# Plain fp32 for the first half's value and gate chunks, and a different set of weight slots

### Which function is being tuned?

```python
D_MODEL, SEQ, FFN_DIM = 2048, 512, 5632          # float32 throughout
h = rmsnorm(x, norm1_g)
u = h @ w_in                                     # 2048 x 5120: value | gate | q | k | v
a_out = conformer_conv_group(u[..., :2 * CONV_CH], ...)   # GLU(value, gate), 31 taps, LayerNorm, swish
b_out = dilated_attention_group(u[..., 2 * CONV_CH:], ...) # 8 heads of 128, bias = slope * distance + log count
mixed = concatenate([a_out, b_out], axis=-1)
x = x + mixed @ w_out                            # 2048 x 2048
x = x + conv_ffn(rmsnorm(x, norm2_g), w_up, ..., w_down)   # 2048 x 11264 and 5632 x 2048
```

### What was edited?

`is_plain` now covers the value and gate chunks of both halves, where it was only the second half: chunks 16 to 23 are no longer split, and `tokens_read`, which leaves plain chunks out, lets the eight slots over `h_high` and `h_low` go after the last k or q chunk of their rows. The constants are cut in two: the distance and log-count tables have a buffer of their own, fetched later, behind a wait for the squares and the token remainders, and a slot (`S_TABLES`) lies over that buffer and `q_rows`, free from unit 56. `S_EXTRA`, used once, becomes `S_PLAIN` over `h_plain`, used for good from unit 64. `S_PROBS_END` is gone. So 18 slots are used for good where there were 17, and one is used once where there were two.

```diff
-K_DIST = K_ID + P
-K_LOGN = K_DIST + S
-K_MEAN = K_LOGN + S
+K_MEAN = K_ID + P
...
-K_ALL = K_SUM + QROWS
+K_KEPT = K_SUM + QROWS
+K_DIST = K_KEPT
+K_LOGN = K_DIST + S
+K_ALL = K_LOGN + S
...
-S_KEYS, S_MIXED, S_PROBS, S_PROBS_END, S_CONV = range(S_TOKENS + 8, S_TOKENS + 13)
-
-S_EXTRA, S_SPARE = S_CONV + 1, S_CONV + 2
+S_KEYS, S_MIXED, S_PROBS, S_PLAIN, S_TABLES, S_CONV = range(S_TOKENS + 8, S_TOKENS + 14)
+
+S_SPARE = S_CONV + 1
 SLOTS = S_SPARE + 1
 
-FREED = {S_KEYS: 52, S_MIXED: 59, S_PROBS: 2 * C_OUT - 4, S_PROBS_END: 2 * C_OUT - 4, S_CONV: 2 * C_OUT - 7,
-         S_EXTRA: 2 * C_MIX, S_SPARE: 2 * C_MIX + 1}
+FREED = {S_KEYS: 52, S_MIXED: 59, S_PROBS: 2 * C_OUT - 4, S_CONV: 2 * C_OUT - 7,
+         S_TABLES: 56, S_PLAIN: 2 * C_MIX, S_SPARE: 2 * C_MIX + 1}
 
 def is_plain(chunk):
 
-    return chunk[0] in ("value", "gate") and chunk[1] == 1 or chunk[0] == "v"
+    return chunk[0] in ("value", "gate", "v")
...
-        if slot in (S_EXTRA, S_SPARE):
+        if slot == S_SPARE:
             del free[slot]
             continue
...
-        con, o = place("constants", [P, K_ALL], F32, o)
+        con, o = place("constants", [P, K_KEPT], F32, o)
...
+        place_slot(S_TABLES, o)
+        last_x_raw = place("x_raw3", [P, 4, S], F32, o)[0]
+        tables, o = place("score_tables", [P, 2 * S], F32, o)
+        q_rows, o = place("q_rows", [P, C], F32, o)
...
-        extra_at = o = r + 4 * KEYS * KC * HB * QROWS
-        h_plain, o = place("h_plain", [P, DT, GROWS], F32, o)
-        e = place_slot(S_PROBS_END, place_slot(S_PROBS, r))
+        e = place_slot(S_PROBS, r)
...
+        h_plain, e = place("h_plain", [P, DT, GROWS], F32, o)
+        o = max(e, place_slot(S_PLAIN, o))
...
-                elif slot == S_EXTRA:
+                elif slot == S_TABLES:
+
+                    sp.wait_ge(bias_ready, HEADS)
+                    sp.wait_ge(q_turned, 2)
+                elif slot == S_PLAIN:
 
                     sp.wait_ge(unit_done, 2 * C_MIX)
...
-            sp.dma_start(con[:], consts).then_inc(const_in, 16)
+            sp.dma_start(con[:], consts[:, 0:K_KEPT]).then_inc(const_in, 16)
+
+            sp.wait_ge(x_squared, DT // 2)
+            sp.wait_ge(h_low_ready, DT)
+            sp.dma_start(tables[:], consts[:, K_KEPT:]).then_inc(tables_in, 16)
             sp.dma_start(par[:, P_G2:], params[:, P_G2:]).then_inc(params_in, 16)
...
-                v.scalar_tensor_tensor(out=bias[0:QROWS, :], in0=con[0:QROWS, K_DIST:K_DIST + S], scalar=SLOPES[e],
-                                       in1=con[0:QROWS, K_LOGN:K_LOGN + S], op0=ALU.mult, op1=ALU.add
+                if e == 0:
+                    dve.wait_ge(tables_in, 16)
+                v.scalar_tensor_tensor(out=bias[0:QROWS, :], in0=tables[0:QROWS, 0:S], scalar=SLOPES[e],
+                                       in1=tables[0:QROWS, S:2 * S], op0=ALU.mult, op1=ALU.add
                                        ).then_inc(bias_ready, 1)
```

More of the change, by code:

```diff
@@ L288, in hybrid_encoder_layer @@
         square_out, e = place("square_out", [P, NCOL], F32, e)
-        o = max(o, e)
+        assert e <= o
+        h_plain, e = place("h_plain", [P, DT, GROWS], F32, o)
+        o = max(e, place_slot(S_PLAIN, o))
         r = o
-        x_raw.append(place("x_raw3", [P, 4, S], F32, r)[0])
-        q_rows, o = place("q_rows", [P, C], F32, r)
-        q_high, o = place("q_high", [P, HEADS, QROWS], F32R, o)
+        x_raw.append(last_x_raw)
+        q_high, o = place("q_high", [P, HEADS, QROWS], F32R, r)
         q_low, o = place("q_low", [P, HEADS, QROWS], F32R, o)
-        mix_high, e = place("mix_high", [P, DT, QROWS], F32R, place_slot(S_EXTRA, extra_at))
-        attn_rows = [place("attn_rows0", [P, NCOL], F32, e)[0]]
-        assert e + 4 * NCOL <= o
+        mix_high, o = place("mix_high", [P, DT, QROWS], F32R, r)
+        first_attn_rows, o = place("attn_rows0", [P, NCOL], F32, o)
+        attn_rows = [first_attn_rows]
         hid, e = place("hidden_parts", [P, 2, KC, 2 * ROWS], F32R, r)
@@ L354, in flat_tiles @@
             return t.rearrange("p (t n) -> p t n", n=ROWS)
-        gain_in, params_in, const_in, res_in = sem("gain_in"), sem("params_in"), sem("const_in"), sem("res_in")
+        gain_in, params_in, const_in, tables_in, res_in = (sem(n) for n in (
+            "gain_in", "params_in", "const_in", "tables_in", "res_in"))
         x_in = [sem(f"x_in{k}") for k in range(DT // 2)]
@@ L490, in fetch @@
                     sp.wait_ge(k_turned, HEADS)
-                elif slot in (S_PROBS, S_PROBS_END):
+                elif slot == S_PROBS:
                     sp.wait_ge(unit_done, 2 * (C_OUT - 3) + 2)
```

### What did one profiled run look like?

How to read it: one execution, slowest core, us unless ns; L and a number is a source line. 1 busy time by engine, 2 the same in 40 slices (tenths; PEclk the granted TensorE clock), 3 DMA queues, 4 the chain that set the end, 5 groups by cost and what they waited for, 6 DMA issues and landing times.

```text
span 684.0 us, 8561 instructions; the slowest of 8 cores (679.2 to 684.0 us)
## 1 busy us (share of the span) xinstructions
PE 644.8 (94%) x3046; PEld 428.7 (63%) x3046; DVE 557.3 (81%) x826; ACT 542.9 (79%) x891; POOL 0.2 (0%) x4
## 2 busy tenths in 40 slices
PE   7999999999998999999989999999998988889877
PEld 4877768764497996555556666666555545445544
DVE  4795964586789438899899999999987979887986
ACT  4876574676799767799989999999878778788885
POOL 0000000000000000000000000000000000000000
PEclk9999999999999999999999999999999999999999
DMA  8985573199999999999999999999999999999992
GB/s 238 335 283 185 185 245 124 66 306 342 341 341 338 330 332 339 317 338 340 337 347 335 335 327 342 341 342 342 334 341 339 338 344 343 336 331 340 344 333 77
DMA packets 29959, 208.10 MB, mean 304 GB/s; under 512 B 3483, under 2 KB 3483, under 8 KB 5531
## 3 DMA queue, kind: packets, MB, share of 16 engines
q1 hardware_dynamic: 29917, 207.56, 90.3%
HBM read 207.02 MB, written 0.52 MB: 303 GB/s over the span
## 4 chain that ended last, share of the span: by engine, by line
PE 41%; DMA 31%; DVE 15%; ACT 9%; issue 3%; SPq 0%; ACTq 0%
DMA w_raw<-w_up_dram 25%; DVE w_low L867 11%; PE acc L1176 6%; PE acc L1178 6%; PE acc L1177 6%; DMA w_raw<-w_down_dram 5%; ACT w_high L556 4%; PE acc L1336 4%; PE side L1176 3%; PE side L1178 3%; PE side L1177 3%; PE side L1387 3%; ACT tap_products L556 2%; PE acc L1419 2%; ACT up_conv L556 1%
## 5 line engine op out<-in xcount | busy, mean ns | idle before, releaser
L867 DVE TENSOR_TENSOR w_low<-w_raw,w_high 128x1024 fp32r<-128x1024 f32 x344 | 405.4, 1220 | 71.5 <-ACT w_high L556 69.1
L556 ACT ACTIVATE w_high<-w_raw 128x1024 fp32r<-128x1024 f32 x344 | 352.1, 1062 | 81.2 <-PE acc L1178 32.9
L1176 PE MATMUL side<-w_high,h_high 128*66 128x512 f32 (+1 forms) x416 | 166.1, 399 | 9.7 <-DVE w_low L867 9.5
L1177 PE MATMUL side<-w_low,h_high 128*66 128x512 f32 (+1 forms) x416 | 163.7, 393 | 0.0
L1178 PE MATMUL side<-w_high,h_low 128*66 128x512 f32 (+1 forms) x416 | 163.6, 393 | 0.0
L1176 PEld LDWEIGHTS side<-w_high,h_high 128*66 128x66 f32 (+1 forms) x416 | 57.5, 138 | 57.5 <-DVE w_low L867 25.1
L1419 PE MATMUL acc<-w_high,hidden_parts 128*128 128x512 f32 x176 | 74.2, 422 | 12.3 <-DVE w_low L867 12.1
L1178 PEld LDWEIGHTS side<-w_high,h_low 128*66 128x66 f32 (+1 forms) x416 | 57.5, 138 | 38.7
L1177 PEld LDWEIGHTS side<-w_low,h_high 128*66 128x66 f32 (+1 forms) x416 | 57.7, 139 | 33.1
L1419 PE MATMUL acc<-w_low,hidden_parts 128*128 128x512 f32 x176 | 69.2, 393 | 0.0
L1419 PEld LDWEIGHTS acc<-w_high,hidden_parts 128*128 128x128 f32 x176 | 33.0, 188 | 33.7 <-DVE w_low L867 26.2
(11 more groups left out here) (148 smaller groups left out, 683.7 us busy)
## 6 DMA issues: line engine op xcount, KB each, us to landing
w_raw<-w_up_dram SPq DMA_DIRECT2D x88, 1024.0 KB, 31.7
w_raw<-w_down_dram SPq DMA_DIRECT2D x43, 1024.0 KB, 32.9
w_raw<-w_in_dram SPq DMA_DIRECT2D x39, 1024.0 KB, 13.2
w_raw<-w_out_dram SPq DMA_DIRECT2D x16, 1024.0 KB, 22.1
x_raw<-x_t_dram SPq DMA_DIRECT2D x8, 512.0 KB, 14.6
w_raw<-x_tok_dram SPq DMA_DIRECT2D x4, 1024.0 KB, 26.7
w_raw<-w_in_dram SPq DMA_DIRECT2D x2, 512.0 KB, 7.4
w_raw<-w_down_dram SPq DMA_DIRECT2D x2, 512.0 KB, 28.2
```

The source lines that it names most:

```text
L556: return nc.scalar.activation(*args, **kwargs)
L867: v.tensor_tensor(w_low[:, n % SPLITS, :], raw(u // 2)[:, HALF * half:HALF * (half + 1)], w_high[:, n % SPLITS, :].bitcast(F32), ALU.subtr ...
L1176: mm(bank, high(j), wh, start=first and j == 0, stop=False)
L1177: mm(bank, high(j), wl, start=False, stop=False)
```

### How fast was the old version?

| | |
|---|---|
| time, median of 3 runs | 684.83 us |
| the profiled execution, its own time | 685.77 us |
| its span, slowest core | 684.0 us (cores 679.2 to 684.0) |
| TensorE (PE) busy | 644.8 us, 94% |
| VectorE (DVE) busy | 557.3 us, 81% |
| ScalarE (ACT) busy | 542.9 us, 79% |
| DMA moved | 208.10 MB, mean 304 GB/s |
| chain that ended last, by engine | PE 41%, DMA 31%, DVE 15%, ACT 9%, issue 3% |

### What happened to the run time?

Run time stayed within half a per cent, up by 0.35%.

The kernel after takes 687.56 us against 684.57 us before (medians of six runs each); the ratio is 1.0035 with a 95% interval of 1.0021 to 1.0048. It is slower by 2.4 us by the ratio and by 3.0 us by the medians. The forecast was 680 us.

A forecast was written before the change was run, and what follows sets the result against it. It took TensorE as the limit around the change and DMA as the limit at the end: 6 to 7 us plus 3 us less 5.4 us leaves about 4 to 5 us, so 684.8 - 4.5 = 680 us, range 670 to 688.

The forecast's parts named there:

- TensorE's extra time: First half's value and gate: eight chunks in plain fp32 at 3.43 us instead of 2.76, 5.4 us more, without TensorE slack.
- The idle DMA time is filled early: At 100 to 140 us: up to 8 MB can land in 27 us of idle DMA time, as eight slots free earlier.
- most of it is lost again at full slots: Mixing stage: it takes chunks slowly, so an earlier stream runs into full slots and not all the filled time survives.
- 4 to 5 us are left: End of the kernel: net gain of the DMA stream after the TensorE delay, about 4 to 5 us.
- The end is set by DMA: Near the end: the chain of waits is single long DMA pieces from 450.39 us, so the stream's gain is the kernel's.
- About two chunks (6 to 7 us) behind its slots: Mixing stage, W_out fetches: the stream was estimated about two chunks, 6 to 7 us, short of its full slots.
- The extra slot gives one chunk (3 us): Mixing stage: the added slot was to give the stream one more chunk, 3 us.
- the case in which the mixing stage caps the stream and the delay passes through: Mixing stage: stream capped completely, slots free 5.4 us later, whole delay reaches the end, 690 us; no separate chance given.

### Why was the prediction wrong?

**The main cause.** The first half's value and gate chunks take TensorE longer in plain fp32 than in the split form, and TensorE, busy throughout that stretch, could not hide it: the last v matmuls start at 255.50 us instead of 250.05. With those chunks alone put back into the split form the kernel took 684.93 us (ratio 1.0000); with only the plain form put into the kernel before it took 687.96 us (1.0050); with 5.1 us of the plain matmuls left out and all else kept, 683.24 us (0.9971). The weight stream, which sets the end, could not stay ahead of the delay, because it was at full slots when the delay reached it. In the kernel after most of the loss is then paid in one wait of SyncE: with the delay kept and only the fetch of `residual_rows` placed three chunks later the kernel took 685.33 us (1.0006).

**TensorE's extra time, right.** The prediction took 5.4 us, from 3.43 us against 2.76 us for a chunk, times eight. The last plain value and gate matmuls moved from 181.05 to 186.49 us, 5.4 us, on cores that both had a low granted clock (0.83) between 10 and 20 us; on cores without it the last v matmuls came 4.0 us later. A plain matmul took 3.43 / 4 = 0.86 us and a split product 0.23 us. "FP8 and Floating Point Precision" of the Trainium skill, section TensorE Precision Notes, has true fp32 as four passes through the array; the ratio here, 3.7, agrees roughly. At that ratio three split products (0.69 us) take less than one plain matmul (0.86 us).

**The idle DMA time is filled early, right; that most of it is lost again at full slots, right; that 4 to 5 us are left, wrong.** 15.2 us of transfers moved into 100 to 140 us, while 4.6 us of idle time came up between 160 and 180 us and 17.0 us between 220 and 280 us. By 300 us the stream was behind, not ahead.

**The end is set by DMA, right.** The last landing moved from 670.70 to 672.54 us, the span from 684.0 to 685.8 us.

**"About two chunks (6 to 7 us) behind its slots", wrong in size.** This was the step that set the forecast: how far the stream was from its full slots in the mixing stage, and so how much lead it could gain there. When SyncE's next W_out fetch gets its slot, at 237.3 us in the kernel before, 61.83 MB had landed; with only the plain form put into that kernel, so that it has the same slots, its stream had run dry at the same event (everything issued had landed, no slot was free) and stood at 63.04 MB. The difference is 1.21 MB, at the 341 GB/s of that stretch 3.5 us, about half of what was taken. I had judged it from fetches that went out one by one, and hadn't compared bytes issued with bytes landed.

**"The extra slot gives one chunk (3 us)", right in bytes.** The dry stream of the kernel after stands at 64.09 MB, 1.05 MB more, and with the slot over the tables taken out again at 63.04 MB. A chunk is 3.1 us at 341 GB/s; in time the slot is shown only roughly (1.0033 without it, 1.0006 with it, on two chips).

So at that moment the lead was 3.5 + 3.1 - 5.4 = 1.2 us, not the forecast 4.5. Two terms that the prediction put at nothing turned it into a lag:

**A dry stream doesn't restart at once.** The stretch from that event to the last v matmuls, in the kernel before and in the kernel after:

```profile
core 2: us, PE busy (x) PEld busy (x) DVE busy (x) ACT busy (x) POOL busy (x), PEclk, DMA share, GB/s
237.00:250.40 13.40, 13.40 (x120) 13.40 (x119) 2.21 (x5) 8.16 (x19) 0.00 (x0) 1.00 1.00 341
```

```profile
242.70:255.50 12.80, 12.80 (x115) 12.80 (x114) 1.97 (x4) 7.60 (x18) 0.00 (x0) 1.00 0.80 270
```

DMA was busy for 0.80 of the 12.8 us after the slots came free: 2.6 us are gone, most of them before the first bytes move, 2.0 us behind the first fetch.

**The wait in front of the residual fetch.** SyncE issues in order. It had issued five W_up fetches by 262.9 us and then stood until 274.84 us in front of the fetch of `residual_rows`, for the split of the chunk in the spare slot, which the new slot plan had moved one chunk on (48 to 49). The five fetches ran out in that time: DMA was 0.84 busy in 260 to 280 us, 3.2 us idle. With this fetch placed three chunks later the kernel took 685.33 us (1.0006 where it was 1.0035, 2.0 us). The same edit in the kernel before gave 1.0011 (0.9992 to 1.0031), no gain; DMA was busy there all through the wait. With the splits put back the longer wait was there too, and DMA was 0.99 busy: the wait costs only a stream that comes to it short of fetches.

**The sum.** 1.2 - 2.6 - 3.2 = -4.6 us of stream, and by 300 us 80.94 MB had landed against 82.58, which is 1.64 MB or 4.8 us. At the end 2.4 us of it are left by the ratio. In the two profiled executions the lag is still 1.33 MB or 3.9 us at 650 us and 1.8 us at the last landing. So most of the catching up falls in the last 20 us, where the core shown moved 410 GB/s (668 to 670 us) while four other cores were down to 72 to 168 GB/s. That the stream was faster because those cores were done is likely and not shown by a run.

**The range.** The prediction named the case in which the mixing stage caps the stream and the delay passes through, at 690 us, as the strongest on the other side. That was the mechanism, at about half its price (2.4 of 5.4 us), and more than half of that was paid in a wait that this case did not name. The 687.56 us lie within 670 to 688, but that is width and not insight, as the forecast was of a gain: the sum took twice the room that there was at the full slots, and counted the lead won there as kept.

### What carries over to other kernels?

A transfer moved into early idle time is worth something only if the buffers downstream can hold it until the stream is the limit again. Look for the last point at which the stream stands at full buffers: what arrives there late is late to the end, so time added to the compute engine ahead of that point is paid, less the lead that the buffers hold there, however much idle DMA time was filled. Count bytes landed against buffers at that event instead of judging the lead from issue times, and look at every wait that stands in order in the issuing queue: one that is free with enough fetches outstanding costs whatever they don't cover (here 3.2 of about 12 us) once the queue has run low.

### What did the runs show of the hardware?

After a dry spell the first bytes moved about 2 us behind the first issue: fetches at 242.79 us, DMA share 0.00 up to 244.8, 0.11 in 244 to 245 and 0.75 in 245 to 246 us. With only the plain form in the kernel before it was 2.2 us (243.58 to 245.8), with six matmuls fewer 1.9 us (237.31 to 239.2). "DMA: Bandwidth & Descriptors" of the Trainium skill, section Latency and other measured facts, gives about 0.6 us to the first byte for the hardware path; the measured time here, for fetches of 1 MB each with 8 cores reading, is about three times that, and the measurement decides.

In plain fp32 each matmul of 128x512 is two records of 0.59 us that follow each other every 0.43 us; eight times the length of one record would make a chunk 4.75 us where it took 3.43.

The lower granted clock (1.2 GHz, 0.50) shows early on some cores and not on others. On core 2 of the kernel before TensorE was busy for 0.42 us of 8 to 10 us; the granted clock was 0.85 in 10 to 12 us, 0.50 from 12 to 14 us, 0.59 in 14 to 15 us and 1.00 after that, which makes the 0.83 of 10 to 20 us. On core 1 of the kernel after TensorE was busy for 1.29 us of 8 to 10 us and the clock stayed at 1.00. The two cores of the kernel before that had the lower clock started their last v matmuls at 250.05 and 250.72 us, the six others at 248.66 us on the mean; that the early clock is the cause of this lag was not tested.
